# The front of a decoder layer: the token-major projection first, its first four tiles by token halves, with the rotation among the latent tiles

### What is the reference?

```python
D_MODEL = 1024; SEQ = 256; DEPTH = 2                      # two layers, all float32
IN_WIDTHS = (768, 256, 32, 512, 768, 24, 2048)            # c_q, c_kv, k_r, n_q, n_kv, n_gate, m_gate

def hybrid_layer(x, ...):
    c_q, c_kv, k_r, n_q, n_kv, n_gate, m_gate = jnp.split(x @ w_in, offsets, axis=-1)

    q = (rms_norm(c_q, mla_q_norm) @ mla_w_uq).reshape(B, S, 8, 64 + 32)
    q_rope = apply_rope(q[..., 64:], *rope_mla)
    kv = (rms_norm(c_kv, mla_kv_norm) @ mla_w_ukv).reshape(B, S, 8, 64 + 64)
    k_nope, v = kv[..., :64], kv[..., 64:]
    k_rope = apply_rope(k_r[:, :, None, :], *rope_mla)[:, :, 0, :]
    y_mla = mla_attention(q[..., :64], q_rope, k_nope, k_rope, v) @ w_branch_mla

    qn = apply_rope(n_q.reshape(B, S, 8, 64), *rope_nsa)
    kvs = n_kv.reshape(B, S, 6, 2, 64)
    k_cmp, k_sel, k_win = (apply_rope(kvs[:, :, i], *rope_nsa) for i in (0, 2, 4))
    kc = compress_blocks(k_cmp, ck_pe, ck_w1, ck_w2)      # blocks of 32 keys, two products and a gelu
    vc = compress_blocks(kvs[:, :, 1], cv_pe, cv_w1, cv_w2)
    y_nsa = nsa_attention(qn, kc, vc, k_sel, kvs[:, :, 3], k_win, kvs[:, :, 5], sigmoid(n_gate)) @ w_branch_nsa

    g_mla, g_nsa = jnp.split(jax.nn.sigmoid(m_gate), 2, axis=-1)
    mixed = (g_mla * y_mla + g_nsa * y_nsa) @ w_out
    x = layer_norm(ALPHA * x + mixed, ln1_g, ln1_b)
    x = layer_norm(ALPHA * x + peer(x, ...), ln2_g, ln2_b)   # 128 x 128 experts, top 16 of 8 heads
    return x
```

### Which lines change?

The token-major projection A becomes the first work of a layer. Its first four tiles are taken by token halves: the first 128 tokens are transposed and multiplied by the high parts of the tiles before the second 128 tokens are normalised and transposed, and the products with the low parts come last, which is also where the four slots are released. The products that kept the clock at a layer's head go. VectorE's rotation of A is spread in pieces between the latent tiles. Behind the key and value expansion come gate tiles 0 and 1, then the transposes of the rotated values, gate tiles 2 and 3, the query transposes, gate tile 4 and the compression products; the key transposes come behind those. ScalarE and VectorE now share the copies of query and key transposes. The low part of the first token half is made by VectorE before it goes on to the second half's statistics.

```diff
--- before.py
+++ after.py
@@ -71,16 +71,14 @@
 
 SLOTS = 4
 N_LAT, N_UQ, N_UKV, N_B, N_A, N_MG, N_BR, N_OUT, N_PQ = 8, 6, 2, 4, 8, 16, 8, 8, 8
-MG_EARLY = 2
-T_LAT = 0
+T_A = 0
+T_LAT = T_A + N_A
 T_UQ = T_LAT + N_LAT
 T_B = T_UQ + N_UQ
 T_UKV = T_B + N_B
 T_MG = T_UKV + N_UKV
-T_A = T_MG + MG_EARLY
-T_MG2 = T_A + N_A
-T_BR = T_MG2 + N_MG - MG_EARLY
-MG_TILE = [T_MG + c for c in range(MG_EARLY)] + [T_MG2 + c for c in range(N_MG - MG_EARLY)]
+T_BR = T_MG + N_MG
+MG_TILE = [T_MG + c for c in range(N_MG)]
 T_OUT = T_BR + N_BR
 T_PQ = T_OUT + N_OUT
 FRONT = T_PQ + N_PQ
@@ -109,10 +107,10 @@
 
 JB, TB = 4, 4
 
-X_XT, X_Q, X_K, X_NQ, X_KT, X_CD, X_HT, X_PC, X_AT, X_XT2, X_PK = 0, 2, 6, 10, 12, 14, 16, 18, 22, 40, 42
-NTR = 44
-
-W_UQ, W_UKV, W_A, W_OUT, W_V = range(5)
+X_XT, X_NQ, X_KT, X_CD, X_Q, X_K, X_HT, X_PC, X_AT, X_XT2, X_PK = 0, 4, 6, 8, 10, 14, 18, 20, 24, 42, 44
+NTR = 46
+
+W_A, W_UQ, W_UKV, W_OUT, W_V = range(5)
 NWIDE = 5
 
 R_LAT, R_LN1, R_LN2 = TT, TT + 1, 2 * TT + 1
...
@@ -593,11 +591,11 @@
 
                 def transposed_hi(first, tt, dst):
                     for cg in range(2):
-                        if tt == 0:
-                            act.wait_ge(tr_ready, l * NTR + first + cg + 1)
+                        if tt == 0 or first == X_XT:
+                            act.wait_ge(tr_ready, l * NTR + first + 2 * tt + cg + 1)
                             src = tr[:, cg]
                         else:
-                            act.wait_ge(wide_x_ready, l * 4 + (2 if first == X_XT2 else 0) + cg + 1)
+                            act.wait_ge(wide_x_ready, l * 2 + cg + 1)
                             src = wide[:, 0, 512 * cg:512 * cg + 512]
                         nc.scalar.activation(dst(2 * tt + cg), src.rearrange("p (c t) -> p c t", c=4),
                                              ACT.Identity).then_inc(tr_hi, 1)
@@ -609,13 +607,15 @@
 
                 split_hi(l, 0, 0)
                 transposed_hi(X_XT, 0, xT_part)
-                for n in range(1, AHEAD):
+                for n in range(1, SLOTS):
                     split_hi(l, 0, n)
                 transposed_hi(X_XT, 1, xT_part)
                 if l == 0:
                     act.wait_ge(angles_ready, 1)
                     nc.scalar.activation(ang[:, 2], ang[:, 0], ACT.Sin).then_inc(sines_ready, 1)
                     nc.scalar.activation(ang[:, 3], ang[:, 1], ACT.Sin).then_inc(sines_ready, 1)
+                for n in range(T_A + 1, T_LAT):
+                    tile_step(l, n)
 
                 for c in range(N_LAT):
                     tile_used(l, (T_LAT + c) // SLOTS, (T_LAT + c) % SLOTS)
...
@@ -656,14 +652,13 @@
                                          scale=scale).then_inc(tr_read[bank], 1)
 
 
-                for first, dst in ((X_Q, qT), (X_K, kT)):
-                    for g in range(4):
-                        tt, hg = divmod(g, 2)
-                        heads_copy(first + g, dst[:QKD, 4 * hg:4 * hg + 4, tt * P:(tt + 1) * P], QKD, g % 2)
-
                 heads_copy(X_NQ, nqT[:, :, 0:P], P, 0, NSA_SCALE)
                 heads_copy(X_KT, nkT[:, :, 0:P], P, 0)
                 heads_copy(X_CD, cmpT[:, :, 0:P], P, 0)
+                for c in range(2, 4):
+                    gate_copy(c)
+                for tt in range(TT):
+                    heads_copy(X_Q + 2 * tt, qT[:QKD, 0:4, tt * P:(tt + 1) * P], QKD, 0)
                 gate_copy(4)
 
                 nb = GROUPS * NCMP
@@ -671,6 +666,8 @@
                 nc.scalar.activation(hid_n[:nb, 0], acc[:nb, A_HID % 2, :P], ACT.Gelu).then_inc(acc_read[A_HID % 2], 1)
                 act.wait_ge(acc_ready, l * NREADY + R_HID + 2)
                 nc.scalar.activation(hid_n[:nb, 1], wide[:nb, 1, :P], ACT.Gelu).then_inc(hid_ready, 1)
+                for tt in range(TT):
+                    heads_copy(X_K + 2 * tt, kT[:QKD, 0:4, tt * P:(tt + 1) * P], QKD, 0)
                 tr_copy(l, X_HT, hid[:, 0], tr[:, X_HT % 2, :nb])
                 gate_copy(5)
 
@@ -893,6 +890,16 @@
                 dve.sem_inc(apart, 1)
                 chain.link(nc.vector.bn_aggr(mv[:, tt], stats[:, tt].rearrange("p c s -> p (c s)")))
 
+            def transposed_lo(layer, nth, g):
+
+                tt, cg = divmod(g, 2)
+                dve.wait_ge(tr_hi, layer * 8 + nth * 4 + g + 1)
+                narrow = tt == 0 or nth == 0
+                src = tr[:, cg] if narrow else wide[:, 0, 512 * cg:512 * cg + 512]
+                part = (slice(None), slice(4 * cg, 4 * cg + 4), slice(tt * P, (tt + 1) * P))
+                nc.vector.tensor_tensor(xT_lo[part], src.rearrange("p (c t) -> p c t", c=4), xT_hi[part].bitcast(F32),
+                                        ALU.subtract).then_inc(tr_read[cg] if narrow else wide_x_read, 1)
+
             def normalise(tt, nth, loads, chain, meanwhile=None):
 
                 nc.vector.tensor_scalar(var[:, tt:tt + 1], mv[:, tt, 1:2], LN_EPS, None, ALU.add).then_inc(var_ready, 1)
@@ -915,6 +922,9 @@
                 dve.wait_ge(x_loaded[tt], 16)
                 statistics(tt, chain)
                 normalise(tt, tt, 32, chain)
+                if tt == 0:
+                    for g in range(2):
+                        transposed_lo(0, 0, g)
             chain.end()
             dve.wait_ge(consts_ready, 1)
 
...
@@ -951,14 +952,12 @@
                     return nc.vector.tensor_tensor(dst, a, b, ALU.add)
 
 
-                if l == 0:
-                    transposed_lo(l, 0, 0)
-                transposed_lo(l, 0, 1)
                 split_lo(l, 0, 0)
                 transposed_lo(l, 0, 2)
-                transposed_lo(l, 0, 3)
                 split_lo(l, 0, 1)
                 split_lo(l, 0, 2)
+                transposed_lo(l, 0, 3)
+                split_lo(l, 0, 3)
                 if l == 0:
                     tab = Steps(dve, tables_step, 0, 19)
                     dve.wait_ge(pos_loaded, 32)
@@ -979,15 +978,7 @@
                                                             op0=ALU.mult, op1=ALU.max))
                     nc.vector.tensor_scalar(ang[:, 1], ang[:, 1], -1.0, float(np.pi / 2), ALU.mult, ALU.add).then_inc(angles_ready, 1)
 
-                dve.wait_ge(small_loaded, l * 48 + 48)
-                for c in range(N_LAT):
-                    dve.wait_ge(lat_hi, l * N_LAT + c + 1)
-                    nc.vector.scalar_tensor_tensor(out=cq_lo[:, c], in0=acc[:, c % 2, :SEQ], scalar=lat_g[:, c:c + 1],
-                                                   in1=cq_hi[:, c].bitcast(F32), op0=ALU.mult,
-                                                   op1=ALU.subtract).then_inc(acc_read[c % 2], 1)
-                    tile_step(l, T_LAT + c)
-
-                for n in range(T_UQ, T_UQ + 3):
+                for n in range(T_A + 1, T_A + 4):
                     tile_step(l, n)
                 if l == 0:
                     dve.wait_ge(sines_ready, 2)
@@ -1002,6 +993,55 @@
                     tab.link(nc.vector.tensor_copy(sin_n[:, :, H2:], ang[:, 2, :, R2:]))
                     tab.link(nc.vector.tensor_scalar(sin_n[:, :, :H2], ang[:, 2, :, R2:], -1.0, None, ALU.mult))
                     tab.end()
+                for n in range(T_A + 4, T_LAT):
+                    tile_step(l, n)
+
+                n = T_LAT - 1
+                tile_used(l, n // SLOTS, n % SLOTS)
+                full, half = [P, ROT, HD], [P, ROT, HD // 2]
+                by_cos = rope_a[:].rearrange("p (h d) -> p h d", d=HD)
+                by_sin = rope_b[:].rearrange("p (h d) -> p h d", d=HD)
+
+                def cos_products(tt):
+                    src = wide[:, tt, :ROT * HD].rearrange("p (h d) -> p h d", d=HD)
+                    st.link(nc.vector.tensor_tensor(by_cos, src, cos_n[:, tt].unsqueeze(1).broadcast_to(full), ALU.mult))
+
+                def sin_products(tt):
+                    src = wide[:, tt, :ROT * HD].rearrange("p (h d) -> p h d", d=HD)
+                    h = HD // 2
+                    st.link(nc.vector.tensor_tensor(by_sin[:, :, :h], src[:, :, h:], sin_n[:, tt, :h].unsqueeze(1).broadcast_to(half),
+                                                    ALU.mult))
+                    st.link(nc.vector.tensor_tensor(by_sin[:, :, h:], src[:, :, :h], sin_n[:, tt, h:].unsqueeze(1).broadcast_to(half),
+                                                    ALU.mult))
+                    nc.vector.tensor_copy(v_win[:, tt], wide[:, tt, ROT * HD:]).then_inc(wide_read[tt], 1)
+
+                def rotated(tt):
+                    st.link(nc.vector.tensor_tensor(rot[:, tt], by_cos, by_sin, ALU.add))
+
+                def by_token(tt):
+                    nc.vector.tensor_copy(nk_tok[:, tt], rot[:, tt, HEADS + GROUPS:].unsqueeze(2).broadcast_to([P, 4, 2, HD]))
+                    nc.vector.tensor_copy(cmp_tok[:, tt, 0], rot[:, tt, HEADS:HEADS + GROUPS].unsqueeze(2).broadcast_to(
+                        [P, GROUPS, 2, HD])).then_inc(tok_ready, 1)
+
+                cos_products(0)
```

(182 more changed lines are left out.)

### What does the profiler show before the change?

One profiled execution on the slowest core, in us unless ns is written; L12 is line 12 of the kernel. 1 busy time (PEld: TensorE's weight loads), 2 busy tenths in 40 slices (PEclk: granted clock), 3 DMA queues, 4 the chain that ended last, 5 costly groups with the idle time before them and its releaser, 6 DMA issues.

```text
span 2235.8 us, 41641 instructions
## 1 busy us (share of the span) xinstructions
PE 2151.8 (96%) x14252; PEld 1932.2 (86%) x14252; DVE 1509.9 (68%) x2794; ACT 1161.9 (52%) x1829; POOL 172.6 (8%) x188
## 2 busy tenths in 40 slices
PE   8989999999999999999998899999999999999998
PEld 7877899999997788788887878999999977878886
DVE  5756757777778855555567567677777797555556
ACT  4446445455458754454444454454545596544553
POOL 2000000000006500000010000000000083000000
PEclk9999999999999999999999999999999999999999
DMA  4622545555551155655556234455555502565554
GB/s 172 232 69 74 163 142 180 186 179 183 182 180 46 38 189 195 206 190 195 173 168 210 74 101 143 152 182 183 180 185 179 179 10 76 196 209 186 196 189 149
DMA packets 96588, 353.38 MB, mean 158 GB/s; under 512 B 11089, under 2 KB 11121, under 8 KB 96273
## 3 DMA queue, kind: packets, MB, share of 16 engines
q1 hardware_dynamic: 94320, 341.90, 46.9%
q0 software_dynamic: 2208, 10.66, 1.4%
HBM read 351.47 MB, written 1.05 MB: 158 GB/s over the span
## 4 chain that ended last, share of the span: by engine, by line
PE 83%; DVE 7%; DMA 3%; issue 3%; ACT 2%; POOL 2%; POOLq 0%; DVEq 0%; ACTq 0%; SPq 0%
PE wide L1439 34%; PE acc L1424 13%; PE acc L1425 13%; PE acc L1426 13%; PE acc L1833 3%; POOL hot_i L536 2%; ACT hot_i L802 1%; DMA raw<-in_front 1%; DVE lo L875 1%; DMA raw<-in_peer_v 1%; PE acc L1718 1%; PE tr L1557 1%; PE acc L1720 1%; PE acc L1719 1%; ACT hi L563 1%
## 5 line engine op out<-in xcount | busy, mean ns | idle before, releaser
L563 ACT ACTIVATE hi<-raw 128x1024 fp32r<-128x1024 f32 x644 | 682.2, 1060 | 543.1 <-DMA raw<-in_peer_v 346.8
L866 DVE TENSOR_TENSOR lo<-raw,hi 128x1024 fp32r<-128x1024 f32 x518 | 634.5, 1225 | 464.6 <-ACT hi L563 461.5
L1424 PE MATMUL acc<-xT_hi,lo 128*128 128x256 f32 x2560 | 734.2, 287 | 16.6 <-issue 6.0
L1425 PE MATMUL acc<-xT_lo,hi 128*128 128x256 f32 x2560 | 730.3, 285 | 0.0
L1426 PE MATMUL acc<-xT_hi,hi 128*128 128x256 f32 x2560 | 730.0, 285 | 0.0
L1424 PEld LDWEIGHTS acc<-xT_hi,lo 128*128 128x128 f32 x2560 | 497.6, 194 | 23.2 <-issue 16.8
L1425 PEld LDWEIGHTS acc<-xT_lo,hi 128*128 128x128 f32 x2560 | 497.6, 194 | 0.2
L1426 PEld LDWEIGHTS acc<-xT_hi,hi 128*128 128x128 f32 x2560 | 497.4, 194 | 0.0
L1439 PE MATMUL wide<-hi,w_lo 128*128 128x512 f32 x1016 | 314.8, 391 | 7.0 <-DVE w_lo L1368 7.0
L1439 PE MATMUL wide<-hi,w_hi 128*128 128x512 f32 x1016 | 313.9, 390 | 0.0
L1439 PE MATMUL wide<-lo,w_hi 128*128 128x512 f32 x1016 | 313.7, 390 | 0.0
(11 more groups left out here) (287 smaller groups left out, 1926.5 us busy)
## 6 DMA issues: line engine op xcount, KB each, us to landing
raw<-in_peer_u SPq DMA_DIRECT2D x256, 512.0 KB, 3.4
raw<-in_peer_v SPq DMA_DIRECT2D x254, 512.0 KB, 3.4
raw<-in_front SPq DMA_DIRECT2D x134, 512.0 KB, 3.5
ln_par<-in_ln POOLq DMA_DIRECT2D x10, 512.0 KB, 5.4
w<-in_cmp_w POOLq DMA_DIRECT2D x2, 2048.0 KB, 8.8
xs<-in_x SPq DMA_DIRECT2D x2, 512.0 KB, 7.3
keys<-in_sub_keys POOLq DMA_DIRECT2D x2, 512.0 KB, 3.7
own_raw<-in_front SPq DMA_DIRECT2D x2, 512.0 KB, 4.5
```

Source lines behind the costliest of these rows:

```text
L563: nc.scalar.activation(hi[:, s], raw[:, s], ACT.Identity).then_inc(hi_done, 1)
L866: nc.vector.tensor_tensor(lo[:, s], raw[:, s], hi[:, s].bitcast(F32), ALU.subtract).then_inc(lo_done, 1)
L1424: mm(dst, lo[:, s, c], xh[:, k], start=k == 0, stop=False)
L1425: mm(dst, hi[:, s, c], xl[:, k], start=False, stop=False)
```

### How long did it take before?

| | before |
|---|---|
| time, median of 3 runs (range) | 2233.84 us (2232.73 to 2241.85) |
| the profiled execution | 2237.59 us, span 2235.8 us, granted clock 0.988 |
| TensorE busy | 2151.8 us (96%) |
| VectorE busy | 1509.9 us (68%) |
| ScalarE busy | 1161.9 us (52%) |
| front tile, load to landing | 3.5 us (median) |
| high part of a tile, ScalarE L563 | 1060 ns each |
| low part of a tile, VectorE L866 | 1225 ns each |

### What was predicted before the run?

TensorE (96% busy) was taken to bound the kernel. Later gains of 5.3 us a layer, less 1 at the head, gave 4.3, twice, 8.6 us; the forecast was 2225 us, range 2209 to 2239.

### Faster or slower?

The edit hardly moved the run time (+0.49%).

| | before | with the change |
|---|---|---|
| time, median of 9 runs (range) | 2237.77 us (2231.02 to 2246.23) | 2248.44 us (2245.28 to 2251.82) |
| ratio to before, 95% interval | | 1.0049 (1.0035 to 1.0063) |
| the profiled execution, its span | 2237.59 us, 2235.8 us | 2251.82 us, 2250.1 us |
| granted clock over the span | 0.988 | 0.984 |

The kernel is slower by 0.5%, where 0.4% faster was forecast; the time lies outside the stated range.

The account below looks back on a forecast made before the run.

Parts of the forecast that it names:

- The head of a layer: At each layer's start: 3 us head start given back waiting for the fifth tile; net 0, perhaps 1 us lost to clock.
- The projection's accumulator: Later in each layer: the token-major projection no longer waits 1.6 us for its accumulator.
- The compression product: Later in each layer: the product with the compression weights no longer waits 2.3 us.
- The query transposes: Later in each layer: copies by two engines save most of a 1.9 us wait, say 1.4 us.
- VectorE has room for the rotation: Among the latent tiles: VectorE can take the spread rotation; no size of its own given.
- The strongest other way: Fifth-tile stall drops the clock in both layers, costing about 10 us each against 5 won: 2246 us; slower overall given 0.12.

### Why was the prediction wrong?

**The main cause.** The change made the kernel 10.7 us slower because the copies of the transposed heads stand, in ScalarE's and VectorE's program order, behind the split of a weight tile that is still being loaded, and on VectorE also behind the rotation of the rope key. Before, the long token-major projection and two more gate tiles lay between the first two gate tiles and the transposes. With the change the transposes follow right behind gate tiles 0 and 1, while the slot for gate tile 4 (counted from 0) has just been released. In the second layer ScalarE then idles 3.03 us for that tile before it makes its high part and copies, and TensorE, with two transpose buffers, waits 4.3 us for ScalarE's copy and 2.4 us for VectorE's, which has 2.1 us of the rope key's rotation ahead of it besides. With only the copies moved ahead of these splits, and the rotation of the rope key behind them, the kernel took 2237.0 us, a ratio of 0.9996 (0.9982 to 1.0009) to before: the whole loss was gone. What each of the two engines' moves is worth is not shown. Nor did any of the forecast gain appear once the loss was gone.

That an engine takes its instructions in program order shows in the trace: the transposes begin at 1223.28 us, yet the copy starts at 1227.86, as soon as the split ahead of it lets it. The Trainium skill, "TensorE: Matmul & The Clock Gate", section "Architectural detail: the array is 16× 32×32, not 1× 128×128", states that the queues of ScalarE and VectorE are strictly first in, first out; the trace agrees, with a copy held for about 4 us behind a wait that it does not need.

Point by point:

- **The head of a layer: 1 us lost.** The forecast was that a head start of 3 us is given back waiting for the fifth tile, because the first four slots are freed only in the last sweep, and that the clock costs perhaps 1 us. The fifth tile's wait measured 3.8 and 3.6 us, and the head with the latent tiles lost 1.1 and 1.2 us in the two layers. With the old order of the transposes, the query and key copies back on ScalarE and the rest of the change kept, the time was 2235.2 us, a ratio of 0.9992 (0.9978 to 1.0005). The sum held, in part by luck: in the second layer the fifth tile was ready 23.6 us after the end of the layer before, where 21.5 was foreseen, and the latent tiles, at the full clock (1.00 against 0.88 before), took 2.6 us less.
- **The projection's accumulator: 1.6 us won.** That wait went, but the first gate tile now waits 1.8 and 1.6 us for its accumulator. VectorE rotates the queries before it reads the small projection out of it. The step failed by looking only at the wait that goes.
- **The compression product: 2.3 us won.** That wait went in both layers. This step held.
- **The query transposes: 1.4 us won by sharing the copies.** They waited 1.6 us for ScalarE and 0.8 us for VectorE in the second layer, against 1.9 us before. ScalarE's copy stands behind the split of gate tile 6 in the same way. The step failed, and the trace of before shows why: 1.6 of its 1.9 us came from a first copy behind a split, which a second engine does not help:

```profile
1221.65 1.06 ACT L563 ACTIVATE hi<-raw 128x1024 fp32r<-128x1024 f32 x1 [0.39 <-DMA raw<-in_front]
1222.61 1.06 ACT L655 ACTIVATE qT<-tr 96x512 f32<-96x512 f32 x2
```

- **What the sum left out.** It had no term for the transposes of the rotated values, whose place the change moves and which waited 0.2 to 0.6 us for a copy before. In the new place they took 10.4 and 11.5 us from the first transpose to the next gate tile in the two layers, against 4.5 and 4.4 us. This is the step that failed and turned the sign: the rotated values were ready early, and the copying engines were not.
- **VectorE has room for the rotation.** Among the latent tiles it has: 21.09 us busy in 23.35, and the eight tiles ran at their 2.9 us each. In the stretch behind, it is busy 30.9 of 62.8 us, but its work stands right ahead of the reads that TensorE waits for. With the copies first it still held TensorE by 2.7 us for the queries' copy and 2.4 us for the first gate tile's accumulator. When the rotation of the queries was moved as well, and the compression weights loaded later, the wait for the accumulator went and one of 2.8 us for the copy of the rotated queries came in its place; the time stayed the same (2237.1 us).
- **The strongest other way** put the time at 2246 us, close to the 2248.4 measured, but that is luck: it blamed the stall for the fifth tile at the head, which the runs refute.

**The clock's part.** With the change the granted clock in the stretch from the first gate tile to the scores was 0.86 in both layers, where it was 0.94 and 0.98 before. From behind the projection on, before had 0.90 and 0.97; from the first transposes on, the change had 0.85 in both. The clock fell in the waits among the transposes: it was 0.51 and 0.50 from the transposes behind the first long wait to gate tile 2. The products of gate tile 2 then start at the lower of the two levels (1.2 of 2.4 GHz): in the second layer their starts lie 0.21 us apart, and 0.12 us at the full clock. The timeline of the change:

```profile
1235.16 0.41 PE L1458 MATMUL acc<-xT_lo,hi 128*128 128x256 f32 x1
1235.38 0.41 PE L1459 MATMUL acc<-xT_hi,hi 128*128 128x256 f32 x1
```

With the copies first, the same products follow 3.9 us of transposes at the full clock:

```profile
1216.62 0.28 PE L1462 MATMUL acc<-xT_lo,hi 128*128 128x256 f32 x1
1216.74 0.28 PE L1463 MATMUL acc<-xT_hi,hi 128*128 128x256 f32 x1
```

A long run of transposes alone did not lower it. In the second layer of the kernel before, the transposes fill 11.1 us ahead of gate tile 4, with no wait over 1.6 us; the granted clock there was 1.00, and the products behind start 0.12 us apart:

```profile
1232.01 0.28 PE L1425 MATMUL acc<-xT_lo,hi 128*128 128x256 f32 x1
1232.13 0.28 PE L1426 MATMUL acc<-xT_hi,hi 128*128 128x256 f32 x1
```

So the lower clock goes with the long waits. Gate tiles 2 and 3 took 7.1 us in the second layer against 5.8 us before; in the first layer they took 6.2 us, and gate tile 4, at 0.62 of the clock, another 1.5 us more than before.

**Where the two profiles do not settle it.** The fronts account for 13 us and the medians differ by 10.7. The stage of the second expert products ran 3 us longer with the change in the first layer and 1.8 us shorter in the second, on products that the change does not touch.

When the 2 MB load of the compression weights was moved behind these transposes, the kernel got slower, 2258.2 us. The collision of that load with a tile's load (6.11 us instead of 3.6) makes the wait longer, but it is not the cause: it stood in the kernel before as well (a tile's load of up to 6.8 us), and the loss disappeared while the load stayed where it was. Moved, it met the next tile whose split stands ahead of a copy, and the wait for the query copies grew from 1.6 to 4.9 us.

### What carries over to other kernels?

When work is moved earlier, ask of every engine that serves it what stands ahead in its program order at the new place, above all an instruction that waits for a load. A copy that frees a buffer of the busiest engine belongs ahead of the preparation of a tile that is needed two steps later. A wait that disappears is won only if the engine behind it has free time at that place; where it works without a pause, the wait comes back a few instructions on.

### What did the runs show that was not expected?

Moving a 2 MB load out of the way of one tile's load cost 10 us instead of winning 4. Beside it the load of gate tile 6 took 6.76 us where it had taken 3.44, and TensorE's wait for the query copy behind that tile's split grew by the same 3.3 us. Pauses of 3.6 and 3.8 us at a layer's head, which were feared for the clock, left the latent tiles behind them at the full clock (1.00), while after waits of 4.3 and 2.4 us among transposes the products started at half the clock.
